# Layer 1's adaLN columns inside the recurrence: row sums on VectorE in place of column products on TensorE

### What is the reference?

```python
mod = jax.nn.silu(c) @ mod_w[i] + mod_b[i]          # 2048 -> 6 * 2048, one vector for each layer
sh_m, sc_m, g_m, sh_f, sc_f, g_f = [m[:, None, :] for m in jnp.split(mod, 6, axis=-1)]
...
def step(state, inp):                                # RWKV-7, 256 steps, 32 heads of 64 x 64
    r_t, w_t, k_t, v_t, kk_t, a_t = inp
    sa = jnp.einsum('bhvk,bhk->bhv', state, kk_t)
    state = (state * w_t[:, :, None, :] - sa[..., None] * (kk_t * a_t)[:, :, None, :]
             + v_t[..., None] * k_t[:, :, None, :])
    return state, jnp.einsum('bhvk,bhk->bhv', state, r_t)
```

### What was edited?

The four `gemv` calls, the column tile `cst`, and ScalarE's copy to `mfin` go. VectorE sums the 16 tiles by `row_steps`, two tiles a call, each step reading the result of the one before. The eight calls stand between its masks and level copies. `adaln_sum` and the loads now wait for the counts of these steps.

```diff
+                def row_steps(kt0):
+                    if not prep:
+                        return
+                    for kt in (kt0, kt0 + 1):
+                        src = slots[ph_chunk.raw(kt // 2)][:, 384 * (kt % 2):384 * (kt % 2) + 384]
+                        v.wait_ge(raw_in[ph_chunk.raw(kt // 2)], ph_chunk.landed(i, kt // 2))
+                        if kt or i:
+                            v.wait_ge(gemv_used, i * KT + kt)
+                        if kt == 0:
+                            v.tensor_scalar(macc[:, 0:384], src, cact[:, 0:1], None, ALU.mult).then_inc(gemv_used, 1)
+                            continue
+                        if kt == KT - 1:
+                            v.wait_ge(mod_summed, ph_chunk.unit(i, -1))
+                        v.scalar_tensor_tensor(mfin[:, 0:384] if kt == KT - 1 else macc[:, 0:384], src,
+                                               cact[:, kt:kt + 1], macc[:, 0:384], ALU.mult, ALU.add).then_inc(gemv_used, 1)
...
                 masked(0)
+                row_steps(0)
                 state(1)
                 decayed(2)
                 masked(1)
+                row_steps(2)
                 state(2)
...
                 doubled(1, 1)
+                row_steps(4)
                 if turn:
                     v.wait_ge(*sc_pe.at("mean", n_))
...
                 doubled(2, 1)
+                row_steps(6)
                 if ahead:
                     kk_norm(i + 1, w)
...
+                row_steps(8)
                 doubled(3, 0)
                 doubled(3, 1)
...
                 doubled(4, 1)
+                row_steps(10)
                 if ahead:
                     b_k(i + 1)
...
+                row_steps(12)
                 doubled(5, 0)
                 doubled(5, 1)
+                row_steps(14)
...
             def adaln_sum(ph, i, u=0):
                 if ph is ph_chunk:
-                    pe.wait_ge(gemv_out, i + 1)
+                    pe.wait_ge(gemv_used, i * KT + KT)
...
                 z_mm(1)
-                if prep:
-                    gemv(i, 0)
...
                 z_mm(5)
-                if prep:
-                    gemv(i, 3)
                 u_mm(5)
                 if prep:
                     adaln_sum(ph_chunk, i)
```

More of the change, by code:

```diff
@@ L388, in trunk @@
         std = take(r1, "std", [P, 2, HD])
-        cst = take(r1, "cst", [P, KT, 32])
         nr8 = take(r1, "nr8", [P, 8])
@@ L417, in trunk @@
         gemv_used = sem("gemv_used")
-        gemv_out = sem("gemv_out")
         const_in, c_in, rows_in, x_in, fox_in, lvl_in, lw_in, out_done = (
@@ L469, in trunk @@
         pr_v = steps("pr_v", "ub0 arb0 lk0 ub1 arb1 lk1 ln tb "
-                     + " ".join(f"u{n}p{p}" for n in range(1, LEVELS) for p in range(2)), "hka nka hw0 one keep cz cst pone")
+                     + " ".join(f"u{n}p{p}" for n in range(1, LEVELS) for p in range(2)), "hka nka hw0 one keep pone")
         sc_pe = steps("sc_pe", " ".join(f"rhs{c} sa{c} m{c} y{c}" for c in range(CH - 1)) + f" rhs{CH - 1} sa{CH - 1} "
@@ L701, in gemv_pieces @@
                     if not at_start(i, k - NR + 1):
-                        sp.wait_ge(gemv_used, i * (KT // 4) + ((k - NR) // 2 + 1))
+                        sp.wait_ge(gemv_used, i * KT + (2 * (k - NR) + 2))
                     sp.dma_start(slots[slot][:, 0:768].rearrange("p (k n) -> p k n", k=2),
@@ L716, in _ @@
             gemv_pieces(ph_chunk.iters - 1)
-            sp.wait_ge(gemv_used, ph_chunk.iters * KT // 4)
+            sp.wait_ge(gemv_used, ph_chunk.iters * KT)
             out_pieces(ph_rwkv_out, w_o, 4, 1, 64)
@@ L1191, in z_out @@
                                           ACT.Copy).then_inc(*pr_a.inc(f"z{n}p{p}"))
-                def gemv_result():
-                    if prep:
-                        sc.wait_ge(gemv_used, i * (KT // 4) + KT // 4)
-                        sc.activation(mfin[:, 0:384], ps[7][:, 0:384], ACT.Copy).then_inc(gemv_out, 1)
                 tokens_out("v", vtok, 1)
@@ L1226, in chunk_lap @@
                 z_out(4)
-                gemv_result()
                 z_out(5)
@@ L1728, in _ @@
             v.memset(keep[:, :].rearrange("p (c s) -> p c s", s=HD)[:, :, 0:1], 0.0).then_inc(*pr_v.inc("keep"))
-            v.memset(cst[:, :, :], 0.0).then_inc(*pr_v.inc("cz"))
-            v.wait_ge(*pr_v.at("cz"))
-            v.tensor_copy(cst[:, :, 0], cact[:, :]).then_inc(*pr_v.inc("cst"))
             v.memset(pcum[:, :, :, 0:1], 1.0).then_inc(*pr_v.inc("pone"))
@@ L2210, in spread_out @@
                 last.then_inc(*name)
[L2212 to L2226, removed]
             def kk_norms(i):
@@ L2417, in chunk_lap @@
                 z_mm(3)
-                if prep:
-                    gemv(i, 1)
                 u_mm(3)
@@ L2427, in chunk_lap @@
                 z_mm(4)
-                if prep:
-                    gemv(i, 2)
                 u_mm(4)
```

### What did one profiled run look like?

How to read it: one execution, slowest core, us unless ns; L and a number is a source line. 1 busy time by engine, 2 the same in 40 slices (tenths; PEclk the granted TensorE clock), 3 DMA queues, 4 the chain that set the end, 5 groups by cost and what they waited for, 6 DMA issues and landing times.

```text
span 3027.1 us, 61192 instructions
## 1 busy us (share of the span) xinstructions
PE 2817.8 (93%) x23962; PEld 2572.0 (85%) x23962; DVE 2075.2 (69%) x2702; ACT 1406.3 (46%) x1965; POOL 143.7 (5%) x160
## 2 busy tenths in 40 slices
PE   3599999899999999997999899997989999999998
PEld 3499999788888889996888788886978888889998
DVE  6877887888888765558864455553786666666555
ACT  1143334455555544337754333332356666664433
POOL 0000000000000000000000223220100000000000
PEclk8699999999999999998999999997999999999999
DMA  8968888778888668782555322221956555556775
GB/s 278 338 221 298 280 290 283 262 251 279 282 281 283 207 192 257 227 256 92 180 180 177 108 89 74 75 92 53 336 176 193 188 182 186 187 185 217 231 252 166
DMA packets 513081, 634.54 MB, mean 210 GB/s; under 512 B 27160, under 2 KB 451976, under 8 KB 512648
## 3 DMA queue, kind: packets, MB, share of 16 engines
q1 hardware_dynamic: 508864, 628.91, 63.2%
q10 hardware_dynamic: 4040, 3.07, 0.3%
HBM read 629.79 MB, written 2.10 MB: 209 GB/s over the span
## 4 chain that ended last, share of the span: by engine, by line
PE 86%; DVE 7%; DMA 2%; issue 2%; ACT 2%; ACTq 0%; SPq 0%; DVEq 0%
PE ps L1966 29%; PE ps L1982 27%; PE ps L1985 14%; PE ps L2169 11%; DVE macc L1279 2%; PE ps L2000 1%; PE ps L2009 1%; DMA raw<-in_fox_w_in 1%; DVE wlo L1257 1%; PE ps L2223 1%; PE ps L2068 1%; DMA xtok<-in_x 1%; PE ps L2071 0%; ACT whi L814 0%; DVE mx L1662 0%
## 5 line engine op out<-in xcount | busy, mean ns | idle before, releaser
L1257 DVE TENSOR_TENSOR wlo<-raw,whi 128x1024 fp32r<-128x1024 f32 x792 | 969.7, 1230 | 534.7 <-ACT whi L814 533.1
L814 ACT ACTIVATE whi<-raw 128x1024 fp32r<-128x1024 f32 x792 | 832.2, 1058 | 888.9 <-PE ps L1985 301.1
L1982 PE MATMUL ps<-xs,whi 128*128 128x512 f32 x3328 | 1174.9, 398 | 29.0 <-DVE xs L1669 15.0
L1985 PE MATMUL ps<-xs,wlo 128*128 128x256 f32 x3328 | 934.2, 281 | 0.0
L1982 PEld LDWEIGHTS ps<-xs,whi 128*128 128x128 f32 x3328 | 627.5, 189 | 181.6 <-issue 27.0
L1966 PE MATMUL ps<-act,whi 128*128 128x256 f32 x3840 | 705.0, 286 | 23.7 <-DVE wlo L1257 23.6
L1966 PEld LDWEIGHTS ps<-act,whi 128*128 128x128 f32 x3840 | 609.4, 195 | 25.7 <-DVE wlo L1257 25.7
L1985 PEld LDWEIGHTS ps<-xs,wlo 128*128 128x128 f32 x3328 | 631.2, 190 | 0.0
L1966 PE MATMUL ps<-act,wlo 128*128 128x256 f32 x1920 | 549.0, 286 | 0.0
L1966 PEld LDWEIGHTS ps<-act,wlo 128*128 128x128 f32 x1920 | 374.5, 195 | 0.0
L1279 DVE SCALAR_TENSOR_TENSOR macc<-raw,cact,macc 128x1024 f32<-128x1024 f32 (+1 forms) x266 | 316.9, 1191 | 8.0 <-DMA raw<-in_mod_w 2.3
(11 more groups left out here) (271 smaller groups left out, 3036.0 us busy)
## 6 DMA issues: line engine op xcount, KB each, us to landing
raw<-in_ffn_w_in SPq DMA_DIRECT2D x352, 512.0 KB, 4.5
raw<-in_mod_w SPq DMA_DIRECT2D x272, 384.0 KB, 4.7
raw<-in_mod_w SPq DMA_DIRECT2D x192, 512.0 KB, 6.1
raw<-in_ffn_w_out SPq DMA_DIRECT2D x176, 512.0 KB, 4.6
raw<-in_fox_w_in SPq DMA_DIRECT2D x96, 512.0 KB, 5.9
raw<-in_fox_w_out SPq DMA_DIRECT2D x32, 512.0 KB, 7.4
raw<-in_rwkv_w_r SPq DMA_DIRECT2D x32, 512.0 KB, 4.5
raw<-in_rwkv_w_k SPq DMA_DIRECT2D x32, 512.0 KB, 4.7
```

The costliest lines, as they stand in the source:

```text
L814: sc.activation(whi[:, half, :, :].rearrange("p k n -> p (k n)"), slots[slot], ACT.Copy).then_inc(w_hi, 1)
L1257: v.tensor_tensor(wlo[:, half, :, :].rearrange("p k n -> p (k n)"), slots[slot], whi[:, half, :, :].rearrange("p k n -> p (k n)").bitcast( ...
L1982: pe.matmul(ps[bank + m][:, :], whi[:, half, k, m * P:m * P + P], src[:, kt, :, :].rearrange("p u s -> p (u s)"), start=kt == 0, stop=Fals ...
L1985: last = pe.matmul(ps[bank + m][:, 0:S], wlo[:, half, k, m * P:m * P + P], src[:, kt, 0, :], start=False, stop=kt == KT - 1, skip_group_ch ...
```

### How fast was the old version?

| what | value |
|---|---|
| time, median of 3 runs | 3017.98 us (3011.81 to 3026.39) |
| profiled execution, its own time | 3028.93 us |
| its span | 3027.1 us |
| busy, share of span: TensorE / VectorE / ScalarE | 2817.8 us, 93% / 2075.2 us, 69% / 1406.3 us, 46% |
| stretch 1907 to 1950 us (about one lap), busy of 43 us: TensorE / VectorE / ScalarE | 41.47 / 23.51 / 13.19 us |
| granted TensorE clock in that stretch | 0.98 |

### Faster or slower?

The kernel now needs 1.8% more time.

The kernel after took 3074.69 us (median; 3062.29 to 3076.97), the kernel before 3016.58 us in the same comparison: a ratio of 1.0185, 95% interval 1.0158 to 1.0212, 58 us more. The forecast was slower, 3048 us; the measured time lies above its range.

A forecast was written before the change was run, and what follows sets the result against it. A lap was taken as bound by TensorE's fixed instruction list and the copies it waits for. Terms of 2.2 + 0.6 + 3.0 - 2.0 = 3.8 us a lap, 30 us for eight, gave 3048 us, 8 in 10 between 3032 and 3064.

The forecast's parts named there:

- steps 4 and 5: Two VectorE sums per lap, said to delay the group norm's mean and with it a ScalarE copy: 0.6 us.
- Steps ahead of the state updates: Steps 0 to 3, right before VectorE's state updates that TensorE waits for: about 1.1 us of delay, twice a lap.
- A step takes 0.55 us, a pair 1.15 us: VectorE's added 384-column steps: 0.55 us each, 1.15 us for two in sequence, 9.2 us a lap.
- Steps 10 to 15: VectorE steps around the last level copies at the lap's end, said to delay TensorE's folding products by 3 us.
- Three of the four groups of column products: First and two middle groups taken off TensorE's chain, 0.78 us each: said to give back about 2 us a lap.
- the fourth group: Last group of TensorE column products in a lap, 0.78 us: not counted among those that give their time back.
- Steps 6 to 9: Four VectorE steps in the middle of a lap's list, said to fit into waits, with nothing added to the sum.

### Why the direction was right and the size wrong

A step here is one of the 16 sums on VectorE; the fold is the six small TensorE products that wait for the last step; a lap is one pass of the recurrence's loop. A doubling is a round of the triangular inverse and starts, for VectorE, with its predicated copies.

**The main cause.** The kernel after is 58 us slower because the 16 steps stand at places in VectorE's fixed list where TensorE waits for what comes behind them, not because VectorE got more to do; over half of the loss of a lap is, by an estimate below, TensorE's lower clock behind these waits. With the same 16 steps moved to places where VectorE had been idle, the kernel took 2987.9 us against 3022.5 us for the kernel before; with all steps but one left out it took 2989.9 us. So the removal of the column products gives back 33 us, and the steps' places take about 91 us, each measured against the kernel before on the same chip (58 + 33; straight across, 3074.7 - 2989.9 = 85).

One lap, cut at the starts of VectorE's instructions in the traces (us). The third column is the kernel after with idle products on TensorE in its waits, where the granted clock was 1.00 throughout; the fourth leaves out steps 4 and 5; the last has all 16 steps at other places:

| from, to | before | after | idle products | without steps 4, 5 | steps moved |
|---|---|---|---|---|---|
| state update 0 to 1 | 3.95 | 5.00 | 5.00 | 5.00 | 3.95 |
| state update 1 to 2 | 3.94 | 5.19 | 5.20 | 5.20 | 3.94 |
| state update 2 to the mask of level 0 | 2.28 | 2.29 | 2.28 | 2.29 | 2.28 |
| that mask to doubling 1 | 8.65 | 7.86 | 7.87 | 7.86 | 7.87 |
| doubling 1 to 2 | 5.18 | 7.57 | 7.45 | 5.19 | 5.18 |
| doubling 2 to 3 | 4.91 | 6.18 | 5.40 | 5.40 | 4.27 |
| doubling 3 to 4 | 5.90 | 4.16 | 4.14 | 4.13 | 5.27 |
| doubling 4 to 5 | 5.51 | 6.76 | 6.76 | 6.76 | 4.25 |
| doubling 5 to the next lap's state update 0 | 6.63 | 9.70 | 7.80 | 9.36 | 5.94 |
| sum | 46.95 | 54.71 | 51.90 | 51.19 | 42.95 |

In the lap before, the clock also stood at 0.50 for 4 us at the lap's end; laps without that have 6.08 in the last row and take 46.40 us.

Point by point:

- *The clock was not in the sum at all.* This is the step that failed: the forecast counted TensorE's waits and put what follows them at nothing. Behind the wait before the fold the granted clock was 0.50 for 4 to 8 us in seven laps, and a group of products took 1.97 us instead of 1.15. With idle products on TensorE in both waits the clock was 1.00 throughout the laps and the kernel took 3056.6 us, 18 us less, although those products held TensorE back by 1.2 us a lap at the fold and 0.6 us at doubling 2. Without these, the table's lap of 51.9 would be 50.1 us, so of the 54.7 us about 4.6 are the lower clock: 3.1 behind the fold (9.70 against 7.80 - 1.2) and 1.5 at doublings 1 to 3. Over the laps that is about 30 us, an estimate; the interval of that run is wide (ratio 1.0065 to 1.0147), so that the clock costs time is shown, its price to a few us is not.
- *Steps ahead of the state updates delay TensorE by 1.1 us twice.* Right: 1.05 and 1.25 us. Before, the update started without idle time, and TensorE took its result without a wait and with nothing to spare (the chain of waits before ran through state update 0 alone, so this had not been read from it). Now it waits for 1.03 and 1.23 us.
- *A step takes 0.55 us, a pair 1.15 us.* A little low: 0.62 and 1.33 us. (A straight line through the two rows it was drawn from, 1.01 us at 768 columns and 0.68 at 512, gives 0.52.)
- *Steps 4 and 5 cost 0.6 us by delaying the norm's mean.* The path was right and the size wrong. The pair took 2.35 us: it starts beside a GpSimd sum over two tensors (1.27 us), and its first step took 1.59 us. In the last lap, where GpSimd has nothing to do, the same pair took 1.33 us, as VectorE's timeline after shows:

```profile
2111.34 1.33 DVE L1834 SCALAR_TENSOR_TENSOR macc<-raw,cact,macc 128x384 f32<-128x384 f32 x2
```

  The Trainium skill ("SBUF — State Buffer", section "SBUF: two separate sides") says that a VectorE operation with two tensors in SBUF and a GpSimd operation that reads SBUF share a pair of ports, and that the later one waits for the whole of the earlier. The trace agrees in size for the first step, which ended about 0.4 us after GpSimd's sum; the second took 0.65 us beside GpSimd's next products and was not held. Behind the pair VectorE's subtraction of the mean came late, so did ScalarE's square of it, and behind that the ScalarE copy that TensorE waited 1.65 us for. Where the clock stayed up behind this wait, the row from doubling 1 to 2 took 6.86 us, 1.7 more than without the pair; a pair of 1.33 us would have cost about 0.7, near the forecast (an estimate). In the table's lap the clock fell too, and the two rows from doubling 1 to 3 took 13.75 us against 10.59 without these steps: 3.2 us, not 0.6. With these two steps alone left out the kernel took 3045.5 us, 29 us less.
- *Steps 10 to 15 hold the fold back by 3 us.* Right but for the clock, and the largest part. With these six left out the kernel took 3025.6 us, 49 us less; the fold waited for nothing, and the last two rows took 4.25 and 5.94 us. After, they took 6.3 us more, of which 3.1 were the clock and 3.2 the delay that was forecast.
- *Three of the four groups of column products give their time back, 2 us a lap.* Right for the three: 0.78, 0.64 and 0.63 us in the rows that end at doublings 1, 3 and 4, with the steps moved. The step that failed is the fourth group, put at nothing: doubling 4 to 5 went from 5.51 to 4.25 us, as TensorE's wait of 0.98 us for the ScalarE copies went with it. In all, with all but one step left out a lap took 42.95 to 43.3 us against 46.4 to 46.95, about 3.6 us.
- *Steps 6 to 9 fit into waits.* Right in sum: they delay doubling 3 by 1.13 us (5.40 against 4.27 us, without steps 4 and 5), and the next row is shorter by as much (4.13 against 5.27).

The forecast sum was 2.2 + 0.6 + 3.0 - 2.0 = 3.8 us a lap. The lap of the table lost 7.76 us: 2.3 at the state updates, 3.2 by steps 4 and 5, 6.3 by steps 10 to 15, less the 4.0 by which a lap is shorter when the steps cost nothing (46.95 - 42.95, of which 0.55 is the lower clock at the end of this lap before). Without the clock's 4.6 us it would have been about 3.2, near the forecast, in part because two errors offset each other: steps 4 and 5 cost 1.1 us more than forecast even so, and the column products gave back more.

The last lap lost only 2.0 us (40.79 to 42.81). GpSimd is idle there, and TensorE waited for 3.0 us before the fold. The clock tells nothing in that lap: it fell 1.8 us after the fold began, when TensorE waited for something else, and before the change it fell at the same place.

### What carries over to other kernels?

Before work goes into an engine's fixed list, look for the instruction right behind the place and ask which engine waits for its result. An idle time that ends with "waits for TensorE" can hold a step if the step stands ahead of the waiting instruction; the same step behind it is on the path. Moving eight calls to such places turned a loss of 58 us into a gain of 35. Price a wait of TensorE by the products behind it as well, as these can run at half the clock: here that was, by estimate, over half of a lap's loss.

### What did the runs show of the hardware that was not expected?

How long TensorE had waited did not tell by itself whether its clock fell. In the kernel after, a wait of 1.65 us was followed by a granted clock of 0.50 for about 4 us in three laps, for about 10 us in two, and stayed at 1.00 in the other two. In the kernel before, a wait of 0.98 us ahead of the fifth doubling was followed by 4 us at 0.50 in two laps of the first seven, while in the kernel after the waits of 1.0 and 1.2 us before the state updates were not. The waits of 3.9 to 4.6 us before the fold were followed by 4 to 8 us at 0.50, counted from its start, in all seven laps that had them.

A plain VectorE product of 384 columns, with one tensor and one column of scalars as inputs, took 0.41 us alone and 1.38 us beside the GpSimd sum over two tensors; the two-tensor step took 0.62 and 1.59 us. A second two-tensor step took 0.65 us beside GpSimd's products of one tensor with a column, so these did not hold it.
